# adaLN tiles and half tiles moved to later and earlier steps, casts in the first steps tied to signals of the scan, and a new order of ticks

## The edit

Layer 0's tiles of `ada_w` are spread as 16 before step 0, none in step 0, 24 in step 1 and 8 in step 2. Layer 1's half tiles go to steps 4, 5, 6 and 8. The 167 casts are distributed anew over the steps, with 8 in step 1 where there were none, and in steps 1 and 2 each cast waits for a named signal of the scan of that step in place of the consumption of a weight chunk. All tick orders are replaced (two of them are shown in part). One load of a residual block is issued at another position in even steps.

```diff
-AD_STEPS = {5: (0, 0), 6: (0, 1), 8: (1, 0), 9: (1, 1)}
+AD_STEPS = {4: (0, 0), 5: (0, 1), 6: (1, 0), 8: (1, 1)}
...
 START_2 = (
-    "scan ci*2 h2 ab h2 scan h2 scan h2 scan h2*3 ab scan ab ci*2 ab ci scan*2 ab*2 scan ab scan*3 ab*2 h2 scan "
...
+    "ab ada*2 ci*2 scan ada scan*4 ab ci ab ada ab*3 ada ci ab scan ci scan*2 ada scan ab scan*3 ada ab scan*2 "
+    "ab*2 ci*2 b2 ada ci h2*3 scan ab ci scan*5 h2 ci ab norm scan*3 norm ci b2 scan*2 h2 scan*5 h2 b2 scan ci "
...
 STEP_ORDER = (
-    "scan ci h2*2 ab ad ab h2 scan fin h2 ab h2*2 scan ci ab scan h2 ad ab ci scan ad h2 ci scan ad*2 h2 gu fin "
...
+    "scan ci ab h2 ab fin h2 scan ad h2 ab scan ci ad ab scan ab h2*3 scan h2 ci h2 ad ci scan gu*2 h2 ad*2 scan "
...
-ADA_GROUPS = {0: 8, 1: 24}
+ADA_GROUPS = {1: 24, 2: 8}
...
+def scan_marks(b):
+
+    m = [("tok", b, q, h) for q in range(3) for h in range(2)] + [("qb", b, c) for c in range(NCH)]
+    m += [("p0", b, i) for i in range(2)] + [("km", b, c) for c in range(NCH)]
+    for lev in range(1, 6):
+        m += [("pq", b, lev, c) for c in range(NCH)] + [("t", b, lev, i) for i in range(2)]
+    return m + [(x, b, c) for c in range(NCH) for x in ("x", "u", "z", "y")]
...
     for s, k in CASTS_IN_STEP.items():
         at_ = [n for n, x in enumerate(STREAM) if x[0] == s]
-        plan_ += [(at_[len(at_) * (2 if s in (4, 12) else 3) * i // (3 * k)], chunks.pop(0)) for i in range(k)]
+        if s < 3:
+            marks = scan_marks(s - 1)
+            plan_ += [(at_[0], chunks.pop(0), marks[len(marks) * i // k]) for i in range(k)]
+            continue
+        plan_ += [(at_[len(at_) * (2 if s in (4, 12) else 3) * i // (3 * k)], chunks.pop(0), None) for i in range(k)]
...
-CASTS_IN_STEP = {2: 32, 3: 24, 4: 10, 5: 7, 6: 7, 7: 19, 8: 10, 9: 7, 10: 20, 11: 22, 12: 9}
+CASTS_IN_STEP = {1: 8, 2: 28, 3: 26, 4: 13, 5: 5, 6: 10, 7: 12, 8: 12, 9: 13, 10: 18, 11: 14, 12: 8}
...
             while k < len(CAST_PLAN) and n == CAST_PLAN[k][0]:
-                pool.wait_ge(*consumed(n - NWB))
+                mark = CAST_PLAN[k][2]
+                pool.wait_ge(*(k_pe.of(*mark) if mark else consumed(n - NWB)))
...
-                if i == (40 if s % 2 else 24) and 2 <= s <= NS:
+                if i == (40 if s % 2 or s == 2 else 30) and 2 <= s <= NS:
                     load_xo(sp, s - 1)
```

More of the change, by code:

```diff
@@ L210 @@
 START_0 = (
-    "ci*8 ada ci ab ci ab ci*2 ab*3 ada ci*3 ab ci*2 b2 ada norm ab norm cp ab cp b2 ada b2 ab*2 a2 ada a2 cp "
-    "b2*3 cp ab*3 b2 ab b2 a2 b2 cp a2 b2 norm b2 a2 b2*4 cp b2*3 norm b2*2 norm a2 b2 a2*2 b2*2 norm*2 ada norm "
-    "a2*2 b2 norm*2 b2 norm ada*2 b2*3 ")
+    "ci*5 ab ci*2 ab*3 ci*3 ab ci*7 norm*2 ab b2 cp ab b2*2 cp*2 ab b2*2 cp ab*3 cp ab a2*2 ab a2 b2*2 ab b2*3 a2 "
+    "b2*2 norm b2*3 cp b2 a2 b2 norm a2 b2*3 norm b2 a2 b2*3 norm*4 b2*2 norm b2*2 a2 norm a2*2 ")
 START_1 = (
[6 rows of a table removed]
-START_2 = (
[5 rows of a table removed]
-STEP_ORDER = (
[9 rows of a table removed]
-LAST_0 = (
[6 rows of a table removed]
[4 rows of a table added]
+    "norm out b2*2 a2 norm ada b2 a2 norm*2 b2 norm b2 norm out b2 out norm out ada b2 norm b2 ada out*3 b2 out "
+    "b2 norm a2*2 out ada out b2 a2 b2*2 ")
+START_2 = (
[5 rows of a table added]
+STEP_ORDER = (
[9 rows of a table added]
+LAST_0 = (
[6 rows of a table added]
 LAST_1 = (
-    "h2 fs h2*2 fs h2*5 gs h2 gs fs gs*4 fin gs*2 fs fin*3 gs fs*2 gs fs fin fs gs*6 fin gs fin*2 gs*28 ds*26 ")
-ADA_GROUPS = {0: 8, 1: 24}
+    "fs h2 fs*2 h2*3 gs h2*5 gs fin fs gs*2 fin*4 gs*2 fs gs fin gs*2 fs gs*10 fin gs*4 fin gs*22 ds*2 fs*2 ds*24 ")
+ADA_GROUPS = {1: 24, 2: 8}
 AB_PROJ = {0: (0, 1), 1: (2, 3), 2: (7, 8), 4: (9, 13), 7: (14, 15), 10: (4, 5), 11: (6, 10), 12: (11, 12)}
@@ L358, in cast_plan @@
         at_ = [n for n, x in enumerate(STREAM) if x[0] == s]
-        plan_ += [(at_[len(at_) * (2 if s in (4, 12) else 3) * i // (3 * k)], chunks.pop(0)) for i in range(k)]
+        if s < 3:
[3 more added lines that the diff above has]
+        plan_ += [(at_[len(at_) * (2 if s in (4, 12) else 3) * i // (3 * k)], chunks.pop(0), None) for i in range(k)]
     assert not chunks
     return plan_
-CASTS_IN_STEP = {2: 32, 3: 24, 4: 10, 5: 7, 6: 7, 7: 19, 8: 10, 9: 7, 10: 20, 11: 22, 12: 9}
+CASTS_IN_STEP = {1: 8, 2: 28, 3: 26, 4: 13, 5: 5, 6: 10, 7: 12, 8: 12, 9: 13, 10: 18, 11: 14, 12: 8}
 CAST_PLAN = cast_plan()
-CAST_NO = {x: k for k, (_, x) in enumerate(CAST_PLAN)}
-assert all(n + 12 < FIRST[x] for n, x in CAST_PLAN), [(n, FIRST[x]) for n, x in CAST_PLAN if n + 12 >= FIRST[x]]
+CAST_NO = {x: k for k, (_, x, _) in enumerate(CAST_PLAN)}
+assert all(n + 12 < FIRST[x] for n, x, _ in CAST_PLAN), [(n, FIRST[x]) for n, x, _ in CAST_PLAN if n + 12 >= FIRST[x]]
 def emit(nc, at, known):
```

## What the kernel has to compute

```python
for l in range(DEPTH):
    mod = (cs @ ada_w[l] + ada_b[l])[:, None, :]          # cs = silu(c)
    sh1, sc1, g1, sh2, sc2, g2 = jnp.split(mod, 6, axis=-1)
    h = rmsnorm(x, norm1_g[l]) * (1.0 + sc1) + sh1
    p = h @ w_in[l]                                       # 1024 -> 3456
    ya = rglru_mixer(...)                                 # "ab" (group A) and a2 in the kernel
    yb = hgrn2_mixer(...)                                 # "ab" (group B) and b2
    yc = rwkv7_mixer(...)                                 # ci, cp, scan, and the head of out
    y = jnp.concatenate([ya, yb, yc], axis=-1) * mix_beta[l]
    x = x + g1 * (y @ w_out[l])
    h = rmsnorm(x, norm2_g[l]) * (1.0 + sc2) + sh2
    x = x + g2 * (silu(h @ w_gate) * (h @ w_up)) @ w_down # 1024 -> 2816 -> 1024
return rmsnorm(x, final_g)
```

## Where the time went without the edit

| | before |
|---|---|
| three runs, median | 2374.96 us |
| the profiled execution, its own time | 2365.88 us |
| its span (slowest core) | 2364.3 us |
| spans of the 8 cores | 2316.2 to 2364.3 us |
| TensorE busy | 2063.5 us, 87% |
| VectorE busy | 1644.2 us, 70% |
| ScalarE busy | 1273.3 us, 54% |
| mean granted TensorE clock of that core | 0.947 |
| moved by DMA | 480.09 MB, mean 203 GB/s |

### Its profile

The page is one execution under the profiler, slowest core; times in us unless marked ns, Lnnn a source line. Parts: engine busy times, 40 slices in busy tenths (PEclk is TensorE's granted clock), DMA queues, the critical chain, the costliest instruction groups (busy, mean ns, idle before and its releaser), DMA issues.

```text
span 2364.3 us, 60382 instructions; the slowest of 8 cores (2316.2 to 2364.3 us)
## 1 busy us (share of the span) xinstructions
PE 2063.5 (87%) x23994; PEld 1319.3 (56%) x23994; DVE 1644.2 (70%) x3467; ACT 1273.3 (54%) x2699; POOL 101.4 (4%) x213
## 2 busy tenths in 40 slices
PE   0657556999999999899999899899999999999987
PEld 0445445656565655556565555656565655656666
DVE  4477947677687969587887948577696859675352
ACT  2454535565656646465755637465665657463231
POOL 1101010000000000000000000000000000000000
PEclk9768667999999999999999999999999999999999
DMA  9969793979488887979697886979456644645577
GB/s 246 245 204 212 193 171 98 206 197 245 145 226 248 230 239 185 233 203 274 170 259 248 198 244 160 224 195 261 117 179 202 208 133 136 222 148 166 177 217 256
DMA packets 213496, 480.09 MB, mean 203 GB/s; under 512 B 25840, under 2 KB 27632, under 8 KB 205296
## 3 DMA queue, kind: packets, MB, share of 16 engines
q1 hardware_dynamic: 198656, 407.00, 57.7%
q0 software_dynamic: 10384, 52.97, 15.0%
q10 hardware_dynamic: 4176, 16.25, 2.3%
HBM read 494.73 MB, written 78.12 MB: 242 GB/s over the span
## 4 chain that ended last, share of the span: by engine, by line
PE 55%; ACT 14%; DVE 13%; DMA 13%; issue 3%; SPq 2%; ACTq 0%; DVEq 0%; POOL 0%; POOLq 0%
PE PS L111 55%; DMA wbf<-wbf 9%; ACT L83 5%; DVE FFN L94 3%; DMA FFN<-ada_w 2%; ACT E L83 2%; ACT RX L83 2%; ACT SG L83 1%; DVE RX L91 1%; DVE NST L94 1%; SPq L2171 1%; ACT SQ L83 1%; ACT U L83 1%; DVE wbf L94 1%; ACT RT L83 1%
## 5 line engine op out<-in xcount | busy, mean ns | idle before, releaser
L111 PE MATMUL PS<-H,wbf 128*128 128x512 bf16 (+1 forms) x3168 | 687.8, 360 | 55.0 <-ACT SG L83 33.7
L111 PE MATMUL PS<-HBF,wbf 128*128 128x256 bf16 x3456 | 434.2, 282 | 66.7 <-DMA wbf<-wbf 33.6
L111 PEld LDWEIGHTS PS<-H,wbf 128*128 128x128 bf16 x3168 | 283.4, 99 | 300.8 <-issue 55.8
L111 PEld LDWEIGHTS PS<-HBF,wbf 128*128 128x128 bf16 x3456 | 335.8, 101 | 138.1 <-DMA wbf<-wbf 36.7
L111 PE MATMUL PS<-FFN,wbf 128*128 128x512 bf16 x1232 | 287.0, 379 | 0.3
L86 ACT CAST RX<-PS 128x384 bf16<-128x384 f32 (+1 forms) x160 | 71.7, 448 | 221.3 <-PE PS L111 221.3
L111 PEld LDWEIGHTS PS<-RX 64*64 64x64 bf16 x6144 | 126.3, 110 | 114.2 <-issue 69.6
L111 PEld LDWEIGHTS PS<-FFN,wbf 128*128 128x128 bf16 x1232 | 116.4, 98 | 124.6 <-DVE FFN L94 2.0
L103 DVE CAST RX<-PS 128x384 bf16<-128x384 f32 (+1 forms) x160 | 82.7, 517 | 146.0 <-PE PS L111 144.7
L111 PE MATMUL PS<-RX 64*64 64x64 bf16 (+1 forms) x6144 | 159.6, 194 | 23.8 <-DVE RX L91 18.8
L94 DVE SCALAR_TENSOR_TENSOR FFN<-PS,MOD,FFN 128x256 f32<-128x256 f32 (+1 forms) x248 | 141.1, 596 | 38.1 <-PE PS L111 38.1
(11 more groups left out here) (226 smaller groups left out, 3529.2 us busy)
## 6 DMA issues: line engine op xcount, KB each, us to landing
wbf<-wbf SPq DMA_DIRECT2D x1154, 256.0 KB, 6.4
wbf<-wts POOLq DMA_DIRECT2D x202, 256.0 KB, 8.5
wbf<-ada_w SPq DMA_DIRECT2D x96, 256.0 KB, 6.7
FFN<-ada_w ACTq DMA_DIRECT2D x27, 512.0 KB, 9.4
FFN<-ada_w SPq DMA_DIRECT2D x21, 512.0 KB, 13.5
xmid<-FFN SPq DMA_DIRECT2D x8, 1024.0 KB, 9.5
xend<-FFN SPq DMA_DIRECT2D x16, 512.0 KB, 13.1
XN<-xend SPq DMA_DIRECT2D x8, 1024.0 KB, 13.2
```

The costliest lines, as they stand in the source:

```text
L111: return self.on(self.eng.matmul(*a, **k))
```

## Timing with the edit

The kernel now needs 1.4% less time.

The change makes the kernel faster by 1.4%: 2341.98 us (median of five runs) against 2370.01 us for the kernel before beside it, ratio 0.9859 with a 95% interval of 0.9817 to 0.9901. Measured once more, beside other kernels, the ratio is 0.9867 (0.984 to 0.9893). Runs disturbed by a lower clock are left out of all ratios, so a ratio can differ from the quotient of the medians beside it.

A forecast was written before the change was run, and what follows sets the result against it. Before about 420 us transfers and short dependent VectorE and ScalarE work set the pace, afterwards TensorE. Gains of 20, 4 and 6 us, with the new order at zero, sum to 30 us: 2375 to 2345 us, range 2312 to 2378 us.

The forecast's parts named there:

- the part after 420 us: After about 420 us: TensorE busy nearly all the time at nearly full clock, so little can be gained.
- the 30 us: Whole kernel: sum of the forecast gains of 20, 4 and 6 us, from 2375 to 2345 us.
- the sum for the first three steps: Steps 0 to 2: some 20 us back from a long transfer plus 4 us for moved tiles and casts.
- 20 us from a 35.9 us transfer in step 2: Start of step 2: spreading casts by tying them to the scan gives back some 20 of 35.9 us.
- 4 us from step 1: Steps 0 to 2: step 0 loses eight tiles, which return in step 2; eight casts load step 1; 4 us gained.
- The reading that the queues' holes could be filled: Step 2: demand badly placed in time, not too large; queues busy 0.96, then 0.66, 0.00 and 0.47 (360 to 420 us).
- a quarter of the waits for weight chunks: 480 to 2000 us: a more even plan of casts may save a quarter of 27.7 us of waits, 6 us.
- The new orders were counted as zero: Steady part: the new order was expected to bring a gain of zero.
- The case that the prediction warned of: Thirteen steady steps: small waits from the new order, 3 us each or 39 us, giving about 2384 us.

## Afterwards

### Why the time was forecast rightly, and for the wrong reasons

**The cause of the measured gain.** The kernel became 1.4% faster (ratio 0.9859) because the copies of weights from f32 to bf16 (casts) and the adaLN half tiles are spread so that TensorE waits for weight chunks in fewer steps, together with new tick orders. In steps 7, 10 and 11 TensorE had waited for weight chunks for a median of 5.6, 6.5 and 6.2 us; this fell to 0.0, 3.0 and 0.0 us, and those steps got 7.7, 5.2 and 7.8 us shorter. Step 4, which got 24 half tiles, paid 8.9 us of it back. Three parts are needed. With the old casts put back the kernel was at 0.9926 of before, with the old tick orders at 0.9932, with the half tiles put back at 0.9934, against 0.9867 for the whole change measured beside the last two. None alone gave a gain in the time of the slowest core that could be measured: 1.0024 for the casts, 0.9976 for the orders, 0.9981 for the half tiles, and 0.999 for casts and half tiles together. Two reservations: these four were measured on other chips than that comparison of the whole change with its parts taken back, and all four kept the residual block's load of the even steps at its old place, whose effect no run shows by itself.

**Where the bound lies.** The forecast took the part after 420 us as one in which little can be gained, since TensorE is busy nearly all the time there. This was wrong. Steps 12 and 14, without a wait for weights, last 126.4 to 127.2 us in both kernels, while steps 7, 10 and 11 lasted about 135 us. A mean of the stretch hid three steps with some 8 us to gain in each. (Steps 5 and 8 had no such wait in the median either and took 129.6 and 130.8 us before, so not all of a step's excess is that wait.)

**The start: 24 of the 30 us were forecast there.** The step of the prediction that failed is the sum for the first three steps, 20 us from a 35.9 us transfer in step 2 and 4 us from step 1. Measured: the end of step 2 came some 3 to 4 us earlier (median of the cores, 404.5 against 408.2 us), and with the whole old start put back the kernel was at 0.9891, so that the start is worth 0.2 to 0.3%, about 6 us; the intervals overlap, so even that is not shown beyond the noise. The reading that the queues' holes could be filled was right: the DMA share between 360 and 420 us rose from 0.66, 0.00 and 0.47 to 0.98, 0.97 and 1.03. But the chain still shows a transfer of 34.45 us for a weight chunk and has a new one of 35.76 us for a residual block (which is now issued later, and for which VectorE waited 4.4 us), and eight adaLN tiles that had been in step 0 are moved in step 2. TensorE's 18.2 us of waits for weight chunks in step 2 (median) are gone; its waits for ScalarE there rose from 11.5 to 20.6 us, and the step got 5.3 us shorter. The overlap was what the prediction had wrong: a long transfer on the chain was taken as time that can be had back, when TensorE waited for only half of it and other waits stood close behind.

**The steady steps: 6 us were forecast, as a quarter of the waits for weight chunks.** The mechanism was right and the size was off: about 17 us came in steps 3 to 17 by the step medians. The waits of the slowest core between 480 and 2000 us fell from 27.7 to 23.3 us only, while its steps 7 and 11 got about 8 and 10 us shorter and step 4 some 9 us longer. A wait costs more than its own length: in step 11 6.5 us of waits and 2.5 us of slower matmuls, at a mean granted clock of 0.97 instead of 1.00 (the level of 2.4 GHz), went together; the clock was at 0.50 (1.2 GHz) for 6.8 us right behind a wait of 3.9 us. The Trainium skill, "TensorE: Matmul & The Clock Gate", section "Part 1: The HAM clock gate", says that the engine's default state is throttled and that activity releases it; by that rule gaps in TensorE's work cost clock as well, and the row agrees (0.97 with the waits, 1.00 without).

**The new orders were counted as zero.** Alone they show no gain (0.9976, with an interval of 0.992 to 1.0032 that would hide several us), but inside the whole change they are worth 0.65%: with the old orders steps 4 to 6 took 7 us and steps 16 and 17 6.6 us more in the median of the cores. The case that the prediction warned of, in which the new order puts 3 us into each steady step, did not come. How the orders bring their gain is not settled. The old orders with casts and half tiles moved, but the old start and the old place of the residual block's load, took 399.4 us for steps 4 to 6, against 405.5 us with the new start and place and 398.5 us in the whole change; and with the old orders step 17 took 99.0 us in one kernel, but 94.9 us in the one with casts and half tiles alone and 95.2 us before, while its cores differ by 8 us.

**The total** was right (2345 us forecast, 2341.98 us measured) by luck: an overestimate of about 18 us in the start met an underestimate of about as much behind it.

### What to carry to other kernels

Put the profile into the kernel's own steps before judging that a stretch has nothing to give: like work that takes 127 us in one step and 135 us in another points to its stalls. Background copies compete with the loads that the matmuls wait for; sum up each step's bytes over all kinds of traffic, and move all kinds together, as levelling one alone moved the stall to the step where another kind stood (131.7 to 141.1 us here). The sum is a guide to where to look and no measure of the stall. Parts of such a change that give nothing one at a time (1.0024, 0.9976 and 0.9981) can still all be needed, so take parts back from the whole as well as adding them singly, give every changed line to one of the parts, and run all of them on one chip.

### What the runs showed of the hardware that was not expected

With 68 weight chunks in step 11 in both kernels, the median time from issue to landing went from 12.0 to 6.9 us when seven of 21 background copies left the step, though they are issued by another engine. The Trainium skill, "DMA: Bandwidth & Descriptors", section "Queues, rings and completion order", states that each DMA engine goes round-robin between the queue rows that have work, packet by packet; this agrees with the row, in which loads on SyncE's queue took longer beside more copies on GpSimd's, though the row does not show the packets' order. Landing time is no sure sign of a stall, though: in step 9 of the whole change, with 14 casts beside them, chunks took 11.0 us to land on the slowest core, and TensorE waited 1.2 us for them there, and 0.0 us in the median of the cores.

The gain of a part can sit in the mean of the cores and miss the slowest: with casts and half tiles moved in the old kernel, the mean over the cores fell by 10 us and the slowest core by 4.5 us, while the whole change took 26.7 us from the mean (2352.5 to 2325.8 us) and 29.6 us from the slowest. In the mean over the cores the parts nearly add up: 8.2 us for the orders alone, 10.2 us for casts and half tiles together (8.5 us for the half tiles alone, none for the casts), 21.9 us for the whole change with the old start. The kernel before itself differed by 0.4% between chips: the comparison with casts and half tiles had it at 2358.9 us, the last one at 2369.1 us.
